# Short convolution and token mix as three products summed in PSUM, begun between the w_in blocks, with the latent norms and gates in the same stage

**Profile.** One profiled execution on the slowest core, in us unless ns is written; L12 is line 12 of the kernel. 1 busy time (PEld: TensorE's weight loads), 2 busy tenths in 40 slices (PEclk: granted clock), 3 DMA queues, 4 the chain that ended last, 5 costly groups with the idle time before them and its releaser, 6 DMA issues.

```text
span 2102.1 us, 36737 instructions
## 1 busy us (share of the span) xinstructions
PE 1853.3 (88%) x14666; PEld 1039.9 (49%) x14666; DVE 734.3 (35%) x1450; ACT 569.8 (27%) x1170; POOL 303.9 (14%) x372
## 2 busy tenths in 40 slices
PE   3986877778999999999859778888799999999994
PEld 1444676744445444444324357776454454444451
DVE  0033467623422222222220435664423222222222
ACT  1023353422222222222220245533212222222222
POOL 0010132206810000000000102250277000000000
PEclk9998998989999999999979987889799999999997
DMA  8844210044999999999556530001469999999990
GB/s 314 330 155 165 104 67 4 14 179 180 388 386 370 386 382 377 376 381 375 231 208 248 192 109 9 5 2 69 160 268 382 381 377 379 378 385 374 384 366 32
DMA packets 97129, 518.67 MB, mean 247 GB/s; under 512 B 16256, under 2 KB 22016, under 8 KB 40064
## 3 DMA queue, kind: packets, MB, share of 16 engines
q1 hardware_dynamic: 81024, 505.64, 61.7%
q10 hardware_dynamic: 16000, 11.55, 1.8%
HBM read 515.27 MB, written 1.90 MB: 246 GB/s over the span
## 4 chain that ended last, share of the span: by engine, by line
PE 81%; DVE 9%; ACT 3%; issue 2%; ACTq 2%; DVEq 2%; DMA 0%; PEldq 0%; PEld 0%
PE P L1261 21%; PE P L726 20%; PE P L1297 11%; PE P L1243 9%; PE P L1309 8%; PE P L923 5%; DVE PR L1809 3%; DVE W L1809 2%; PE P L752 1%; ACTq L1397 1%; PE P L1281 1%; DVE z L1809 1%; DVE ring L1809 1%; PE P L1226 1%; PE P L1273 1%
## 5 line engine op out<-in xcount | busy, mean ns | idle before, releaser
L1261 PE MATMUL P<-ring,PR 128*64 128x512 f32 x2080 | 457.6, 592 | 2.1 <-DVE PR L2335 1.4
L1261 PEld LDWEIGHTS P<-ring,PR 128*64 128x64 f32 x2080 | 151.4, 137 | 295.3 <-issue 295.3
L726 PE MATMUL P<-ring,hT 128*128 128x512 f32 (+2 forms) x640 | 262.9, 575 | 19.9 <-ACT PR L1696 9.1
L1809 DVE TENSOR_TENSOR PR<-P,PR 128x512 f32<-128x512 f32 (+2 forms) x176 | 107.5, 651 | 402.1 <-ACT PR L1731 375.5
L1297 PE MATMUL P<-W,z 128*64 128x512 f32 x1040 | 237.5, 598 | 2.3 <-ACT z L1722 2.3
L726 PEld LDWEIGHTS P<-ring,hT 128*128 128x128 f32 x640 | 124.1, 207 | 156.7 <-issue 136.6
L1243 PE MATMUL P<-z,PR 128*128 128x128 bf16 x2080 | 178.2, 219 | 0.1
L1731 ACT ACTIVATE PR<-P 128x512 bf16<-128x512 f32 x130 | 70.5, 594 | 366.1 <-PE P L1297 366.1
L1309 PE MATMUL P<-PR,z 128*128 128x512 bf16 x520 | 157.9, 386 | 10.5 <-DVE z L1809 10.5
L1243 PEld LDWEIGHTS P<-z,PR 128*128 128x128 bf16 x2080 | 135.5, 98 | 52.4 <-issue 52.4
L1243 PE MATMUL P<-z 128*128 128x128 bf16 x1040 | 143.0, 219 | 0.0
(11 more groups left out here) (371 smaller groups left out, 2311.3 us busy)
## 6 DMA issues: line engine op xcount, KB each, us to landing
ring<-in_moe_w_gu SPq DMA_DIRECT2D x130, 2048.0 KB, 10.4
W<-in_moe_w_down SPq DMA_DIRECT2D x130, 1024.0 KB, 8.5
ring<-in_ada_w SPq DMA_DIRECT2D x24, 2048.0 KB, 10.5
ring<-in_w_in SPq DMA_DIRECT2D x20, 1024.0 KB, 7.9
ring<-in_w_out SPq DMA_DIRECT2D x4, 2048.0 KB, 8.6
ring<-in_shared_w_gu SPq DMA_DIRECT2D x2, 2048.0 KB, 9.5
ring<-in_w_in SPq DMA_DIRECT2D x4, 672.0 KB, 5.5
PR<-in_gdn_conv ACTq DMA_DIRECT2D x6, 384.0 KB, 12.6
```

The lines of the kernel that those rows point to most:

```text
L726: return pe.matmul(out, lhsT, rhs, start=start, stop=stop)
L1261: last = pe.matmul(P[64 * s:64 * s + 64, gb, :], xe[i][:, k, 64 * s:64 * s + 64], v3(ring[s0 + s][:, :], KD)[:, k, :], start=k == 0, stop= ...
L1809: return dve.tensor_tensor(out, p, q, op)
```

**Timings so far.**

| what | us |
|---|---|
| time, median of 3 (2103.68 to 2104.08) | 2104.05 |
| profiled execution: its own time, and its span | 2103.88, 2102.1 |
| busy in the span: TensorE, VectorE, ScalarE, GpSimd | 1853.3, 734.3, 569.8, 303.9 |
| chain that ended last, share: TensorE, VectorE, ScalarE | 81%, 9%, 3% |
| layer 1: last w_in copy to the first score, by the chain of waits | 1178.39 to 1250.78 |
| one table load of ScalarE (ACT_TABLE_LOAD) in this stage | 1.28 |

**Task.**

```python
def short_conv(z, w):                       # taps on the token before, itself, the token after
    zp = jnp.pad(z, ((0, 0), (pad, pad), (0, 0)))
    out = zp[:, 0:T] * w[0]
    for j in range(1, GDN_CONV):
        out = out + zp[:, j:j + T] * w[j]
    return out

def token_shift(z, mu_prev, mu_next):
    zp = jnp.pad(z, ((0, 0), (1, 0), (0, 0)))[:, :-1]
    zn = jnp.pad(z, ((0, 0), (0, 1), (0, 0)))[:, 1:]
    return z + mu_prev * (zp - z) + mu_next * (zn - z)

z = jnp.einsum('btd,dp->btp', h, lp['w_in'])
cq = rmsnorm(zm[..., :Q_LORA], lp['mla_q_norm'])
ckv = rmsnorm(zm[..., Q_LORA:Q_LORA + KV_LORA], lp['mla_kv_norm'])
qkv = jax.nn.silu(short_conv(zg[..., :GDN_CONV_CH], lp['gdn_conv']))   # then l2norm of q and k
g = -jnp.exp(a_log) * jax.nn.softplus(a + dt_bias); beta = jax.nn.sigmoid(b)
m = jnp.einsum('bd,de->be', jax.nn.silu(cvec), ada_w) + ada_b           # six modulation vectors a layer
```

**Change tried.** The ten convolutions become one PSUM tile each: VectorE scales z by the two neighbour weights before the shift into four pairs of buffers, GpSimd scales the centre in place, and three products (`prev`, `next`, identity) are summed in PSUM; ScalarE copies the tile to z, with SiLU for the first four. Four of them run after w_in block 3, four after block 5 and two after the latent transposes. The norms of the latents and the gates move beside the w_in blocks. The modulation parts 2 and 3 of the second pair run together after block 3, before the four convolutions; the four parts of this layer's third pair move behind `qpe`, and the decay product behind `kT`. Tanh and sigmoid of the low-rank inputs follow the q copies. The diff, cut to its core:

```diff
+CONVS = [(g, c) for c in range(5) for g in range(2)]
 def chunk_parts(l, c):
-    return [(l, 1, c - 1)] if 1 <= c <= 4 else []
+    return [(l, 1, q) for q in {1: [0], 2: [1], 3: [2, 3]}.get(c, [])]
+def chunk_convs(c):
+    return CONVS[0:4] if c == 3 else []
...
-    t += [(("cqT", g), "A") for g in range(2)] + [(("ckvT", b), "A") for b in range(3)] + [(("modT", l, 2), "V")]
-    t += [(("qT", k), "A") for k in range(2)] + [(("qpe", g), "V") for g in range(2)]
+        t += [(("conv",) + q, "A") for q in chunk_convs(c)]
+    t += [(("conv",) + q, "A") for q in CONVS[4:8]]
+    t += [(("cqT", g), "A") for g in range(2)] + [(("ckvT", b), "A") for b in range(3)]
+    t += [(("conv",) + q, "A") for q in CONVS[8:10]]
+    t += [(("qT", k), "A") for k in range(2)] + [(("qpe", g), "V") for g in range(2)] + [(("ada", l, 2), "A")]
     t += [(("qpeT", g), "A") for g in range(2)]
-    t += [(("kT", h), "A") for h in range(HEADS)] + [(("v", b), "V") for b in range(3)]
+    t += [(("kT", h), "A") for h in range(HEADS)] + [(("modT", l, 2), "V"), (("decay",), "V")]
+    t += [(("v", b), "V") for b in range(3)]
     t += [(("score", g, h), "A") for g, h in ATTEND[0:2]]
     for i, (g, h) in enumerate(ATTEND):
...
+        conv_sq = [PR[:, 5760:6272], PR[:, 6272:6784]]
+        conv_t = [[W1[:, o:o + CONV], W1[:, o + CONV:o + 2 * CONV]] for o in range(4160, 7232, 2 * CONV)]
...
+                def convolve(g, c):
+                    n = CONVS.index((g, c))
+                    b = tile(l, ("conv", g, c))[:, 0:CONV]
+                    pe.wait_ge(z_mid, l * 10 + n + 1)
+                    mm(b, cst("prev"), conv_t[n % 4][0], True, False)
+                    mm(b, cst("next"), conv_t[n % 4][1], False, False)
+                    mm(b, ident, z[:, g, SHIFTED[c]:SHIFTED[c] + CONV], False, True).then_inc(filled, 1)
...
-                for g in range(2):
-                    for c, c0 in enumerate(SHIFTED):
-                        for s, shift in (("zp", "prev"), ("zn", "next")):
-                            b = tile(l, (s, g, c))
-                            mm(b[:, 0:CONV], cst(shift), z[:, g, c0:c0 + CONV], True, True).then_inc(filled, 1)
-                for q in range(4):
-                    ada_part(l, 2, q)
-                b = tile(l, ("decay",))
-                pe.wait_ge(gates_v, l * 4 + 4)
...
+                    for q in chunk_convs(c):
+                        convolve(*q)
+                for q in CONVS[4:8]:
+                    convolve(*q)
...
-                turn_ada(l, 2)
+                for q in CONVS[8:10]:
+                    convolve(*q)
...
+                for q in range(4):
+                    ada_part(l, 2, q)
...
+                turn_ada(l, 2)
+                b = tile(l, ("decay",))
+                pe.wait_ge(gates_v, l * 4 + 3)
+                for d in range(2):
...
+                pe.wait_ge(lora_z, l + 1)
...
+                def latent_squares():
...
+                    act.dma_start(kpe[:, 1, :], a["cache_mla_kpe"][0, l:l + 1, :, :].rearrange("a t c -> (a t) c")
+                                  ).then_inc(ctx_in, 16)
+                    for g in range(2):
+                        act.activation(cqn[:, g, :], z[:, g, 0:QL], ACT.Square, accum_out=sm["ss"][:, 4 * g:4 * g + 1])
+                        act.drain()
+                        act.activation(ckvn[:, 2 * g, :], z[:, g, QL:QL + KVL], ACT.Square,
+                                       accum_out=sm["ss"][:, 4 * g + 1:4 * g + 2])
+                        act.drain()
+                    act.nop().then_inc(latent_sq, 1)
+                def convolved(g, c):
+                    name = ("conv", g, c)
+                    done(act.activation(z[:, g, SHIFTED[c]:SHIFTED[c] + CONV], f(l, name)[:, 0:CONV],
+                                        ACT.Silu if c < 2 else ACT.Copy), name)
+                def gates():
+                    act.drain()
+                    act.nop().then_inc(silu_done, 1)
+                    for g in range(2):
+                        act.activation(z[:, g, Z_GATE:Z_GATE + 256], z[:, g, Z_GATE:Z_GATE + 256], ACT.Silu)
+                    act.activation(beta, z[:, :, Z_AB + 8:Z_AB + 16].rearrange("p g (d h) -> p d g h", d=2), ACT.Sigmoid)
+                    act.wait_ge(gates_v, l * 4 + 1)
+                    act.activation(sm["nalog"], small["a_log"], ACT.Exp)
+                    act.activation(sm["t16"], sm["t16"], ACT.Exp)
+                    act.drain()
+                    act.activation(sm["t16"], sm["t16"], ACT.Ln, bias=1.0).then_inc(gates_a, 1)
+                    act.wait_ge(gates_v, l * 4 + 2)
+                    act.activation(sm["nqk"], sm["nqk"], ACT.Ln)
+                    act.drain()
+                    act.activation(sm["nqk"], sm["nqk"], ACT.Exp, scale=-0.5).then_inc(gates_a, 1)
+                    act.wait_ge(ckv_ready, l * 3 + 3)
+                    act.dma_start(new_ckv[0, l:l + 1, :, :].rearrange("a t c -> (a t) c"), ckvn[:, 0, :]
+                                  ).then_inc(ckv_out, 16)
+                    act.dma_start(new_kpe[0, l:l + 1, :, :].rearrange("a t c -> (a t) c"), kpe[:, 0, :]
+                                  ).then_inc(ckv_out, 16)
                 for c in range(ZC):
                     for g in range(2):
                         name = ("z", c, g)
...
+                    if c == 1:
+                        latent_squares()
+                    if c == 2:
+                        act.wait_ge(latent_eps, l + 1)
+                        act.activation(sm["rs"][:, 0:4], sm["st8"][:, 0:4], ACT.Ln)
+                        act.drain()
+                        act.activation(sm["rs"][:, 0:4], sm["rs"][:, 0:4], ACT.Exp, scale=-0.5).then_inc(latent_rs, 1)
+                    for q in chunk_convs(c):
+                        convolved(*q)
+                    if c == 3:
+                        gates()
+                for q in CONVS[4:8]:
+                    convolved(*q)
...
+                for q in CONVS[8:10]:
+                    convolved(*q)
...
+                act.drain()
+                for g in range(2):
+                    act.activation(z[:, g, Z_WD:Z_WD + 128], z[:, g, Z_WD:Z_WD + 128], ACT.Tanh)
+                for g in range(2):
+                    act.activation(z[:, g, Z_GD:Z_GD + 128], z[:, g, Z_GD:Z_GD + 128], ACT.Sigmoid)
+                act.drain()
+                act.nop().then_inc(lora_z, 1)
+                stage_ada(l, 2)
...
-                take_ada(l, 1)
-                for g in range(2):
-                    for c, c0 in enumerate(SHIFTED):
-                        m0 = CONV * c
-                        bp, bn = f(l, ("zp", g, c)), f(l, ("zn", g, c))
-                        done(tt(conv_t[0], bp[:, 0:CONV], mix3[:, 0, m0:m0 + CONV], ALU.mult), ("zp", g, c))
-                        done(tt(conv_t[1], bn[:, 0:CONV], mix3[:, 1, m0:m0 + CONV], ALU.mult), ("zn", g, c))
-                        dve.drain()
-                        tt(conv_t[0], conv_t[0], conv_t[1], ALU.add)
-                        dve.drain()
-                        dve.wait_ge(z_mid, l * 10 + (5 * g + c + 1))
-                        tt(z[:, g, c0:c0 + CONV], z[:, g, c0:c0 + CONV], conv_t[0], ALU.add).then_inc(conv_done, 1)
-                        dve.drain()
...
+                def neighbours(n):
+                    g, c = CONVS[n]
+                    zc = z[:, g, SHIFTED[c]:SHIFTED[c] + CONV]
+                    if n >= 4:
+                        dve.wait_ge(filled, tiles.filled(l, ("conv",) + CONVS[n - 4]))
+                    tt(conv_t[n % 4][0], zc, mix3[:, 0, CONV * c:CONV * c + CONV], ALU.mult)
+                    tt(conv_t[n % 4][1], zc, mix3[:, 1, CONV * c:CONV * c + CONV], ALU.mult).then_inc(conv_in, 1)
...
+                dve.wait_ge(empty["A"], tiles.emptied(l, ("z", 2, 1)))
+                for n in range(4):
+                    neighbours(n)
+                dve.wait_ge(small_in, l * (16 * 13) + 16 * 13)
+                dve.wait_ge(latent_rs, l + 1)
...
+                dve.wait_ge(empty["A"], tiles.emptied(l, ("z", 3, 1)))
...
+                dve.wait_ge(silu_done, l + 1)
...
+                take_ada(l, 1)
+                dve.wait_ge(empty["A"], tiles.emptied(l, ("z", 4, 1)))
+                for n in range(4, 8):
+                    neighbours(n)
+                dve.wait_ge(empty["A"], tiles.emptied(l, ("z", 5, 1)))
+                for n in range(8, 10):
+                    neighbours(n)
...
                 pool.wait_ge(mix_c, l + 1)
-                for g in range(2):
-                    for c, c0 in enumerate(SHIFTED):
-                        pool.wait_ge(filled, tiles.filled(l, ("zn", g, c)))
-                        zc = z[:, g, c0:c0 + CONV]
-                        pool.tensor_tensor(zc, zc, mix3[:, 2, CONV * c:CONV * c + CONV], ALU.mult).then_inc(z_mid, 1)
+                for n, (g, c) in enumerate(CONVS):
+                    pool.wait_ge(conv_in, l * 10 + n + 1)
```

(133 more changed lines are left out.)

**Outcome.** The edit saved 1.4% of the run time.

The kernel after took 2074.4 us, median of 4 runs (2068.18 to 2083.57), against 2104.07 us before; the ratio is 0.9856, 95% interval 0.9828 to 0.9883. Run a second time beside other kernels it took 2079.49 us against 2103.93, ratio 0.9887 (0.9857 to 0.9918). The first four runs of the kernel before lie closer together (2103.68 to 2107.4) than its 14 runs in the second comparison (2097.44 to 2111.12), so both kernels spread by some 14 to 15 us from run to run.

What follows compares the result with a forecast made beforehand. TensorE, then a serial VectorE/ScalarE handover, was taken to bound the stage; 19.6, 28.3 and 16.3 us make 64.2 against 72.6, 8.4 a layer, 17 us for two layers, giving 2087 us, range 2079 to 2096.

Steps and rivals of the forecast that it cites:

- The removed work: VectorE/ScalarE handover between w_in blocks and decay product: 42.4 us a layer leave the path, hidden beside the w_in blocks.
- The 30 shift products at 19.6 us: Convolutions on TensorE: 30 products at 0.65 us each join the path, 19.6 us a layer, 7.9 of it between the blocks.
- The four modulation parts at 16.3 us: This layer's parts, until now in VectorE's shadow, come onto TensorE's path at 16.3 us, not 7.7, with waits for loads.
- The transposes, latent products and decay product at 28.3 us "as before": TensorE's work up to the first scores, decay product included, keeps its old length of 28.3 us a layer.
- some tenths: TensorE's clock: fewer idle gaps should give back some tenths of a us at the higher clock.
- The sum: From the end of w_in to the scores: 64.2 us against 72.6, 8.4 a layer, 17 us for two layers.
- The way to end slower: ScalarE's gates, about seven 1.28 us table loads between block copies, delay TensorE over 8.4 us a layer; slower: chance 0.04.

**Why the prediction was wrong: the direction and the path were right, the length of what stays on the path was not.**

**The main cause.** The change takes a serial handover of about 42 us a layer, from the last w_in block to the decay product, off the path: VectorE's and ScalarE's work now runs beside w_in blocks that keep TensorE busy, and TensorE, no longer idling there, does most of what follows at its higher clock. The stage from the first w_in product to the first score fell from 158.78 to 146.11 us in layer 0 and from 160.28 to 146.48 in layer 1, 26.5 of the 27.8 us between the two profiled spans. With the first four convolutions and the gates put back behind the last block, and everything else as in the new kernel, TensorE waited 12.24 us in layer 0 for the work that follows from them on VectorE, the stage was 17 us a layer longer, and the kernel took 2111.17 us, more than the old one. That shows the overlap to carry the gain. What the sum in PSUM saves by itself was not measured; without the overlap it did not make up for the modulation parts, which had lost their cover.

**The removed work: right.** It was said that the handover would leave the path. It did: TensorE has no gap from the blocks to the last convolution, and up to the first scores no wait for VectorE or ScalarE is left, where the old kernel took 41.85 us in layer 0 from the first shift product to the decay product.

**The 30 shift products at 19.6 us: right.** They took 7.85 us between the blocks, 7.74 behind them and 3.87 behind the transposes, 19.5 in all.

**The four modulation parts at 16.3 us: right.** The old handover had hidden them; the forecast put them on the path with their waits for loads. They took 16.12 us, with 5.68 and 1.35 us of waiting for the reloaded slots. With two of the parts moved ahead of the q products the wait was 0.86 us, the stage 7.7 and 8.0 us shorter and the kernel at 2057.54 us: the wait was on the path, as the sum had it.

**The transposes, latent products and decay product at 28.3 us "as before": this step failed.** That was the old stretch of 30.23 us less an idle gap of 1.96. In the new kernel they took 1.64, 7.87 and 13.58 us, 23.1 in all. The old rows had been read as prices of the work, but they were prices at a granted clock of 0.83. The decay product, the latent transposes, and parts of the q and k products, in the old kernel:

```profile
176.29 1.84 PE L726 MATMUL P<-small,consts 128*128 128x8 f32 x8 [6.18 <-DVEq L1957]
177.98 1.52 PE L837 MATMUL P<-consts,W 128*128 128x128 f32 x6
...
182.07 6.03 PE L726 MATMUL P<-W,ring 128*128 128x256 f32 x24
...
193.52 7.02 PE L726 MATMUL P<-W,ring 128*128 128x384 f32 x16
```

In the new kernel:

```profile
150.88 0.82 PE L845 MATMUL P<-consts,W 128*128 128x128 f32 x6
...
156.39 5.34 PE L740 MATMUL P<-W,ring 128*128 128x256 f32 x24
...
181.29 5.33 PE L740 MATMUL P<-W,ring 128*128 128x384 f32 x16
...
186.92 0.96 PE L740 MATMUL P<-small,consts 128*128 128x8 f32 x8
```

For the return to the higher clock the prediction had allowed only "some tenths" of a us a layer. Filling the idle gaps of the old kernel with products whose results nobody uses brought the granted clock of that stretch to 1.00 and its length from 30.23 and 30.46 us to 25.02 and 25.03, with no other work moved; less the same 1.96 us that is 23.1 again. So 5.2 us a layer of the stage's gain of 13.2 are the clock. Of TensorE's two levels, 1.2 and 2.4 GHz, the old stretch ran in part at the lower one, after an idle gap of 6.18 us. The Trainium skill says in "TensorE: Matmul & The Clock Gate", Part 1, that "the default state is throttled, and activity releases the throttle". The granted clock of 0.83 behind the idle gaps, and of 1.00 with the gaps filled, agrees with it.

**The sum.** With that term at 23.1 us the forecast's sum is 19.5 + 16.1 + 23.1 = 58.7 us against 72.6 in the old kernel from the last w_in copy to the first score, 13.9 a layer, where 8.4 had been forecast; the time would have been put at 2076 us and not at 2087, and 2074.4 were measured. Layer 1 shows 13.8. Layer 0 shows 12.7, mostly because in this profile the first two blocks took 29.13 us and not 27.70; in a second profile of the new kernel they took 27.70, and layer 0 gained 13.9. Two layers are 26.5 us in the profiles against the 16.8 forecast; the runs gave 29.7 and, in the second comparison, 24.4 us.

**The way to end slower: it did not come.** It was that ScalarE's table loads between the copies of blocks 3 and 4 hold TensorE back. Seven loads had been counted; five stood between these copies, one before the SiLU of the convolutions and four in the gates. The timeline of ScalarE in the new kernel, from the gates on:

```profile
121.44 1.28 ACT L1496 ACT_TABLE_LOAD   x1
122.73 0.21 ACT L1496 ACTIVATE small<-z 128x16 f32<-128x16 f32 x1
122.95 1.28 ACT L1498 ACT_TABLE_LOAD   x1
...
124.61 1.28 ACT L1501 ACT_TABLE_LOAD   x1
...
126.28 1.28 ACT L1505 ACT_TABLE_LOAD   x1
...
127.69 0.58 ACT L1515 ACTIVATE z<-P 128x512 f32<-128x512 f32 x1
133.83 0.60 ACT L1515 ACTIVATE z<-P 128x512 f32<-128x512 f32 x1 [5.56 <-PE P L740]
```

ScalarE is through before the second half of block 4 is filled, with 5.56 us to spare. "ScalarE: Activation LUTs" of the Trainium skill, What ACT_TABLE_LOAD costs, gives 1283 ns for the load, and a drain of about 1380 ns with it. The load agrees with 1.28 us here; the loads start 1.51 to 1.67 us apart with one or two activations between them, so no such drain shows.

**Given back, and not forecast.** Behind the first scores, and so outside the stage, tanh and sigmoid of the low-rank inputs are now ScalarE's last functions before the attention, so its first exponential needs a table load on the path: TensorE waits 1.72 us for it in each layer instead of 0.45, and the products behind it start slower (2.07 us for eight instructions that took 1.16). In the timeline of the new kernel:

```profile
195.45 1.28 ACT L1576 ACT_TABLE_LOAD   x1 [8.31 <-DVE small L2035]
...
197.38 0.35 PE L915 MATMUL P<-consts,W 128*128 128x128 f32 x1 [1.72 <-ACTq L1579]
...
198.82 2.07 PE L740 MATMUL P<-consts,small 128*128 128x128 f32 x8
```

**What stays open.** Everything outside the two stages took 1774.0 to 1783.0 us in six profiles of programs that are alike there. That spread is as large as a third of the gain, and it may be why the two comparisons give 29.7 and 24.4 us; that was not shown. Which of TensorE's stretches runs in part at the lower clock differs from profile to profile, as the 29.13 and 27.70 us for the same two blocks of the same kernel show; what decides it was not tried. Nor was it measured what the convolutions and the gates beside the blocks are worth apart from each other.

**What to carry to other kernels.**

Before a duration behind an idle gap goes into a sum, look at the granted clock of its stretch: if the change closes the gap, the work behind it can get shorter too (here from 28.3 to 23.1 us), and filling the gap with unused products measures by how much. Where work of the other engines is moved beside a busy matrix engine, price what TensorE loses cover for as well: loads that had run in the old wait come onto the path, and splitting their users around other products hides them again.

**What the runs showed of the hardware that was not expected.**

Sixteen unused products a layer, put into waits of the old kernel, made it faster: 2088.5 against 2103.93 us, ratio 0.9921 (0.9893 to 0.9949). The stretches behind the waits of the two layers became 10.6 us shorter together, at a granted clock of 1.00 instead of 0.83 and 0.82. An idle gap can cost more than its length: with a new wait of 12.24 us, after the first convolutions and the gates were put back behind the blocks, the stage was 17 us longer, and the three products right behind the wait took 4.39 us instead of 2.26.

The end of an expert loop takes different times in the same code. The last product of layer 0 ended at 1068.89 us in the old kernel and VectorE took the sums at 1073.21, 4.3 us later, released by TensorE's sequencer behind the skipped blocks. In the new kernel it was 0.15 us in one profile and 1.18 in another, and in the old kernel with idle products 2.25. The old kernel, then the new one:

```profile
1073.21 2.48 DVE L1809 TENSOR_TENSOR PR<-P,gateB 128x512 f32<-128x512 f32 x4 [8.52 <-PEq L1358]
```

```profile
1063.89 2.48 DVE L1846 TENSOR_TENSOR PR<-P,gateB 128x512 f32<-128x512 f32 x4 [5.58 <-PE P L1329]
```
